# 24 mixed expert units instead of 25, and four context output tiles among them

### Which function is being tuned?

```python
# first block: 64 experts, 8 for each token, in float32
w = w / jnp.sum(w, axis=-1, keepdims=True) * ROUTED_SCALE
gates = jnp.sum(jax.nn.one_hot(eidx, N_EXPERTS) * w[..., None], axis=-2)
hg = jnp.einsum('cd,edf->cef', xc, w_eg)      # w_eg, w_eu: (64, 1024, 256)
hu = jnp.einsum('cd,edf->cef', xc, w_eu)
a = jax.nn.silu(hg) * hu * gch[..., None]
routed = jnp.einsum('cef,efd->cd', a, w_ed)   # w_ed: (64, 256, 1024)
...
# second block, for the latent tokens and for the 256 context tokens
z = h @ w_in
u, v, g_a, x_b, g_b = jnp.split(z, [A_W, 2 * A_W, 3 * A_W, 3 * A_W + B_W], axis=-1)
v = layer_norm(v, v_g).reshape(bsz, L // CHUNK, CHUNK, A_HEADS, A_HEAD_DIM)
sv = jnp.einsum('bnphc,hqp->bnqhc', v, s_w) + s_b.T[:, :, None]
y_a = u * sv.reshape(bsz, L, A_W) * jax.nn.silu(g_a)
f = jnp.real(jnp.fft.fft2(xb, axes=(1, 3), norm='ortho'))
y_b = f * jax.nn.silu(g_b)
return jnp.concatenate([y_a, y_b], axis=-1) @ w_out
```

### What was edited?

The units become 24. A new kind X holds three parts: 64 and 32 slots for one of the three fullest experts (96 in all) and 32 for one of the emptiest. 3 X, 13 P and 8 Q cover the 64 experts; the fourth fullest expert has 64 slots where it had 128, and rank 26 has 64 where it had 32. Four of the eight context output tiles become steps among the units. The first slab of context weights is loaded to a place of its own, outside the ring, where the sums are put later, right after the first block's output projection. TensorE reads the loop's trip count after the third last unit instead of after the last one.

```diff
-KINDS_OF_UNITS = "PQPPQSQPPQPPQPPQSQSPQSPPQ"
-FIRST_RANK = dict(S=0, P=4, Q=26)
+KINDS_OF_UNITS = "PQPQPPQPPQPQPPQPPPQPPPPQ"
+PARTS = dict(X=((64, 0, 0), (32, 0, 64), (32, 1, 0)), P=((64, 0, 0), (64, 1, 0)), Q=tuple((32, g, 0) for g in range(4)))
+LARGE = 3
...
+    pairs, quads, large, out = LARGE, LARGE + 24, 0, [("P", (E - 2, E - 1))]
     for k in KINDS_OF_UNITS[1:]:
+        if k == "P" and large < LARGE and len(out) > 3:
+            out.append(("X", (large, E - 3 - large)))
+            large += 1
...
-           + [("z", 10), ("z", 11), ("z", 14), ("z", 15), ("sp", 2), ("sp", 3), ("fold", 0)])
-AFTER_HALF = {(1 + n // 2, n % 2): step for n, step in enumerate(CONTEXT)}
+           + [("z", 10), ("z", 11), ("z", 14), ("z", 15), ("sp", 2), ("sp", 3), ("fold", 0), ("fold", 1)]
+           + [("o", d) for d in range(4)])
+AFTER_HALF = {(1 + n // 2, n % 2): step for n, step in enumerate(CONTEXT) if step != ("fold", 1)}
...
+        first_slab = ar(7504, SLAB, 8, 256)
...
+                if kind == "o":
+                    oabc(i, 7)
+                    return
...
-                    if i % 2 == 0:
+                    if i == 0:
+                        pe.wait_ge(S("first_in"), 16)
+                    elif i % 2 == 0:
                         held[kind] = take_slab(("ab", 2 + i // 2))[1]
+                    w = first_slab if i < 2 else eight(held[kind])
...
-                        for g in range(G):
-                            mm = mmul(o[W * g:W * g + W, :], xg[:, kk, W * g:W * g + W], w[g][:, k, :], start=(kk == 0), stop=(kk == KT - 1))
+                        for g, _, at, n_slots in parts:
+                            mm = mmul(o[at:at + n_slots, :], xg[:, kk, at:at + n_slots], w[g][:, k, :], start=(kk == 0), stop=(kk == KT - 1))
...
             for m in range(LAST + 1):
                 unit(m)
+                if m == LAST - 2:
+                    pe.wait_ge(S("listed"), 1)
+                    more = pe.value_load(more_i[0:1, 0:1], min_val=0, max_val=MORE // UN)
...
-            pe.wait_ge(S("listed"), 1)
-            more = pe.value_load(more_i[0:1, 0:1], min_val=0, max_val=MORE // UN)
...
-            oabc(0)
+            oabc(4, 4)
...
-            oabc(1)
-            oabc(2)
+            oabc(5, 1)
+            oabc(6, 2)
             rms_sums("sum3", 5, 256, squared="sq3")
-            for d in range(3, KT):
-                oabc(d)
+            oabc(7, 3)
...
+                if n >= RING and slab_end[n - RING] == ("wo", 7):
+                    done(sp, ("wo", 7))
+                    sp.dma_start(first_slab, slabs_d[slabs_at["ab"] + 2].rearrange("p (k c) -> p k c", k=8)).then_inc(S("first_in"), 16)
```

More of the change, by code:

```diff
@@ L45, with slots_of @@
 GSTEP = 3 * (E + 1) + 1
-SHAPES = dict(S=(1, 128), P=(2, 64), Q=(4, 32))
-KINDS_OF_UNITS = "PQPPQSQPPQPPQPPQSQSPQSPPQ"
-FIRST_RANK = dict(S=0, P=4, Q=26)
+KINDS_OF_UNITS = "PQPQPPQPPQPQPPQPPPQPPPPQ"
+PARTS = dict(X=((64, 0, 0), (32, 0, 64), (32, 1, 0)), P=((64, 0, 0), (64, 1, 0)), Q=tuple((32, g, 0) for g in range(4)))
+LARGE = 3
 def units():
-    at, out = dict(FIRST_RANK), [("P", E - UN)]
+    pairs, quads, large, out = LARGE, LARGE + 24, 0, [("P", (E - 2, E - 1))]
     for k in KINDS_OF_UNITS[1:]:
-        out.append((k, at[k]))
-        at[k] += SHAPES[k][0]
-    assert (at["S"], at["P"], at["Q"]) == (FIRST_RANK["P"], FIRST_RANK["Q"], E - UN)
+        if k == "P" and large < LARGE and len(out) > 3:
+            out.append(("X", (large, E - 3 - large)))
+            large += 1
+        elif k == "P":
+            out.append((k, (pairs, pairs + 1)))
+            pairs += 2
+        else:
+            out.append((k, tuple(range(quads, quads + 4))))
+            quads += 4
+    assert (pairs, quads, large) == (LARGE + 24, E - 2 - LARGE, LARGE)
+    return out
+def slots_of(kind):
+    at, out = 0, []
+    for w, g, place in PARTS[kind]:
+        out.append((g, place, at, w))
+        at += w
     return out
@@ L813, in expert_slabs, with oabc @@
             def expert_slabs(m, j):
-                kind, r = UNITS[m]
-                got = [take_slab(("exp", r + g, j)) for g in range(SHAPES[kind][0])]
+                got = [take_slab(("exp", r, j)) for r in UNITS[m][1]]
                 return [w.rearrange("p (k c) -> p k c", c=512) for w, _ in got], [n for _, n in got]
             held = {}
+            def oabc(d, b):
+                if d % 2 == 0:
+                    held["oab"] = take_slab(("oab", d // 2))[1]
+                n = held["oab"]
+                o = open_group(("oabc", d), b)
+                for j, k in enumerate((4, 5, 6, 7, 0, 1, 2, 3)):
+                    if d == 0:
+                        if k >= 4:
+                            done(pe, ("fbc", k - 4))
+                        else:
+                            pe.wait_ge(S("y_c"), k + 1)
+                    mm = mmul(o[:, 0:T], eight(n)[:, k, P * (d % 2):P * (d % 2) + P], y_c[:, k, :], start=(j == 0), stop=(j == KT - 1))
+                close_group(mm, ("oabc", d))
+                if d % 2:
+                    slab_end[n] = ("oabc", d)
             def context_step(m, half):
@@ L834, in context_step @@
                             h_tile("h3c", k)
-                        mm = mmul(o[:, 0:T], eight(held[kind])[:, k, P * (i % 2):P * (i % 2) + P], hT[:, k, T:2 * T],
+                        mm = mmul(o[:, 0:T], w[:, k, P * (i % 2):P * (i % 2) + P], hT[:, k, T:2 * T],
                                   start=(k == 0), stop=(k == KT - 1))
@@ L859, in context_step @@
                 close_group(mm, (kind + "c", i))
-                if kind in ("z", "v") and i % 2:
+                if kind in ("z", "v") and i % 2 and (kind, i) != ("z", 1):
                     slab_end[held[kind]] = (kind + "c", i)
             def unit(m):
-                kind, r = UNITS[m]
-                G, W = SHAPES[kind]
+                kind, ranks_of = UNITS[m]
+                parts = slots_of(kind)
                 o = open_group(("gu", m), 5)
@@ L882, in unit @@
                         for t in range(TT):
-                            for g in range(G):
-                                mm = mmul(og[W * g:W * g + W, 0:3], chosen[m % 2][:, t, W * g:W * g + W], g3[:, t, 3 * (r + g):3 * (r + g) + 3],
+                            for g, _, at, n_slots in parts:
+                                r = ranks_of[g]
+                                mm = mmul(og[at:at + n_slots, 0:3], chosen[m % 2][:, t, at:at + n_slots], g3[:, t, 3 * r:3 * r + 3],
                                           start=(t == 0), stop=(t == 1))
@@ L911, in unit @@
                     for f in range(2):
-                        for g in range(G):
-                            mm = mmul(o[W * g:W * g + W, :], aT[:, f, W * g:W * g + W], w[g][:, 2 * f + c, :], start=(f == 0), stop=(f == 1))
+                        for g, _, at, n_slots in parts:
+                            mm = mmul(o[at:at + n_slots, :], aT[:, f, at:at + n_slots], w[g][:, 2 * f + c, :], start=(f == 0), stop=(f == 1))
                     close_group(mm, ("y", m, c))
@@ L1955, in choose @@
             def choose(m):
[L1957 to L1962, removed]
+                kind, ranks_of = UNITS[m]
+                if kind == "X":
+                    for r, at, n_slots in ((ranks_of[0], 0, 96), (ranks_of[1], 96, 32)):
+                        src = ranked[:, :, r:r + 1]
+                        last = v.tensor_tensor(chosen[m % 2][:, :, at:at + n_slots], bc(cc("iota"), [0, 2], [1, n_slots]),
+                                               bc(src, [src.ap[1][0], 2], [0, n_slots]), ALU.is_equal)
+                else:
+                    G = len(ranks_of)
+                    W = P // G
+                    src = ranked[:, :, ranks_of[0]:ranks_of[0] + G] if m else first2
+                    last = v.tensor_tensor(chosen[m % 2].rearrange("p t (g w) -> p t g w", g=G), bc(cc("iota"), [0, 2], [0, G], [1, W]),
+                                           bc(src, [src.ap[1][0], 2], [1, G], [0, W]), ALU.is_equal)
+                last.then_inc(S("chosen_made"), 1)
             choose(0)
@@ L1995, in _, with context_residual @@
             choose(1)
+            def context_residual(d):
+                full(dve, ("oabc", d))
+                emptied(residual(("oabc", d), d, T, 2 * T, mod2[:, 16 + d, 1:2]), ("oabc", d))
             def context_out(m, half):
@@ L2001, in context_out @@
                     ada(3)
+                elif kind == "o":
+                    context_residual(i)
                 elif kind == "fb":
@@ L2121, in _ @@
                 emptied(v.tensor_copy(acc[:, b // 2, 512 * (b % 2):512 * (b % 2) + 512], bank[b][:, :]), ("sums", b))
[L2122 to L2126, removed]
+            context_residual(4)
             for g in range(4):
@@ L2138, in _ @@
             gains(0, 0)
-            context_residual(1)
-            context_residual(2)
+            context_residual(5)
+            context_residual(6)
             mean("n3", "sum3")
@@ L2144, in _ @@
```

(9 more changed lines are left out.)

### Where does the old version spend its time?

One profiled execution on the slowest core, in us unless ns is written; L12 is line 12 of the kernel. 1 busy time (PEld: TensorE's weight loads), 2 busy tenths in 40 slices (PEclk: granted clock), 3 DMA queues, 4 the chain that ended last, 5 costly groups with the idle time before them and its releaser, 6 DMA issues.

```text
span 1169.0 us, 17400 instructions
## 1 busy us (share of the span) xinstructions
PE 1114.5 (95%) x7064; PEld 754.5 (65%) x7064; DVE 413.2 (35%) x998; ACT 302.0 (26%) x640; POOL 53.5 (5%) x86
## 2 busy tenths in 40 slices
PE   5899999999999999999999999999699999999998
PEld 2787686688745446446555545354288888887567
DVE  0699655432623211221212132222241121340951
ACT  1223315501511211211221121122131221211951
POOL 0010202104000000000000000000000001100001
PEclk8899999999999999999999999999999999999999
DMA  9999448945699998999999999999954334230000
GB/s 386 384 403 393 159 151 331 420 157 202 243 369 393 388 422 341 408 411 402 394 383 422 390 420 420 409 422 389 408 226 144 132 121 144 73 144 1 1 1 36
DMA packets 47840, 334.42 MB, mean 286 GB/s; under 512 B 5360, under 2 KB 6736, under 8 KB 7568
## 3 DMA queue, kind: packets, MB, share of 16 engines
q1 hardware_dynamic: 45360, 327.96, 70.0%
q10 hardware_dynamic: 2176, 3.37, 0.8%
q0 software_dynamic: 224, 1.97, 0.4%
HBM read 332.23 MB, written 1.05 MB: 285 GB/s over the span
## 4 chain that ended last, share of the span: by engine, by line
PE 81%; DMA 12%; DVE 4%; SPq 1%; issue 1%; ACT 0%; ACTq 0%; DVEq 0%
PE bank L874 12%; PE bank L469 11%; DMA ring<-experts 9%; PE bank L913 6%; PE bank L1020 5%; PE bank L786 5%; PE bank L808 4%; PE bank L835 4%; PE bank L1121 2%; PE bank L696 2%; PE bank L995 2%; PE bank L1072 2%; PE bank L711 2%; PE bank L484 2%; PE bank L376 2%; DMA ring<-stream 2%
## 5 line engine op out<-in xcount | busy, mean ns | idle before, releaser
L874 PE MATMUL bank<-ring,arena 128*32 128x512 f32 (+2 forms) x1024 | 184.9, 610 | 17.3 <-DMA ring<-experts 17.0
L469 PE MATMUL bank<-hT,ring 128*128 128x256 f32 x704 | 157.0, 384 | 1.7 <-ACT hT L1304 1.7
L469 PEld LDWEIGHTS bank<-hT,ring 128*128 128x128 f32 x704 | 135.1, 193 | 22.7 <-issue 4.1
L874 PEld LDWEIGHTS bank<-ring,arena 128*32 128x32 f32 (+2 forms) x1024 | 58.1, 127 | 125.5 <-issue 125.4
L913 PE MATMUL bank<-ring,arena 128*32 128x512 f32 (+2 forms) x512 | 91.2, 597 | 4.0 <-DMA ring<-experts 4.0
L786 PE MATMUL bank<-arena 128*128 128x128 bf16 x1200 | 75.2, 219 | 0.3 <-ACT arena L1459 0.3
L786 PEld LDWEIGHTS bank<-arena 128*128 128x128 bf16 x1200 | 69.6, 98 | 9.1 <-issue 6.1
L2052 DVE TENSOR_TENSOR arena<-bank,arena 128x512 f32<-128x512 f32 x50 | 34.6, 692 | 97.9 <-ACT arena L1485 97.9
L808 PE MATMUL bank<-arena 128*128 128x512 bf16 x300 | 68.8, 379 | 0.0
L2040 DVE SCALAR_TENSOR_TENSOR arena<-bank,arena 128x256 f32<-128x256 f32 x25 | 12.1, 484 | 143.8 <-ACT arena L1478 138.0
L1459 ACT COPY arena<-bank 128x512 f32<-128x512 f32 x50 | 29.3, 586 | 125.8 <-PE bank L786 125.8
(11 more groups left out here) (366 smaller groups left out, 1427.9 us busy)
## 6 DMA issues: line engine op xcount, KB each, us to landing
ring<-experts SPq DMA_DIRECT2D x192, 1024.0 KB, 10.3
ring<-stream SPq DMA_DIRECT2D x119, 1024.0 KB, 9.4
arena<-consts POOLq DMA_DIRECT2D x1, 1664.0 KB, 12.8
resid<-x SPq DMA_DIRECT2D x1, 1024.0 KB, 5.1
resid<-ctx ACTq DMA_DIRECT2D x1, 1024.0 KB, 11.5
arena<-rpb ACTq DMA_DIRECT2D x2, 438.0 KB, 25.8
out<-arena SPq DMA_DIRECT2D x3, 256.0 KB, 2.3
cs<-consts ACTq DMA_DIRECT2D x1, 577.5 KB, 8.1
```

The costliest lines, as they stand in the source:

```text
L469: mm = mmul(o[:, 0:n_tok], w[:, k, t * P:(t + 1) * P], hT[:, k, 0:n_tok], start=(k == 0), stop=(k == KT - 1))
L874: mm = mmul(o[W * g:W * g + W, :], xg[:, kk, W * g:W * g + W], w[g][:, k, :], start=(kk == 0), stop=(kk == KT - 1))
```

### How long did it take before?

| | |
|---|---|
| time, median of 3 | 1171.49 us |
| time of the profiled execution | 1170.85 us |
| its span | 1169.0 us |
| PE busy | 1114.5 us, 95% |
| DVE busy | 413.2 us, 35% |
| ACT busy | 302.0 us, 26% |
| chain that ended last | PE 81%, DMA 12%, DVE 4% |
| in that chain, by line | gate and up L874 12%, DMA ring<-experts 9%, down L913 6% |
| granted clock in the 40 slices | 0.8 in the first two, then 0.9 or more |
| moved by DMA | 334.42 MB, mean 286 GB/s |

### Faster or slower?

Change in run time: +2.3%.

The kernel after takes 1199.99 us (median of 4 runs, 1196.29 to 1201.89), the kernel before 1172.23 us: a ratio of 1.0229 (95% interval 1.0189 to 1.0269), so it is slower by some 28 us. The profiled execution took 1198.6 us and has a span of 1196.7 us, beside 1169.0 us.

A forecast was written before the change was run, and what follows sets the result against it. The slab stream was taken to bound the units, and TensorE what follows. Tiles -14.5, a slab +2.5, the mix -3 and the early read -1 sum to -16, giving 1155.5 us, between 1149 and 1166.

The forecast's parts named there:

- The step that failed: In the units: an X unit should cost what a P does, as its three parts stand side by side.
- Four tiles and the earlier read of the trip count: Behind the last unit: four output tiles leave the path, 14.5 us less; reading the trip count ahead may give another 1 us.
- a slab more: In the units' load stream: two output slabs join, the first context slab leaves, so it grows by one slab, 2.5 us.
- evener mix: In the units: a more even mix of unit kinds lets fewer loads wait for a free slot, put at 3 us less.
- TensorE's work was to fall: In the units: the removed unit takes 16.8 us, four output tiles put 14.5 us back, so only about 2.5 us less.
- The claim that the slabs, not TensorE, set the end of the units: In the units: the stream of expert slabs sets when the last unit can finish; TensorE alone sets what follows.
- the other reading: In the units: should TensorE bound most, the removed 16.8 us come off but the tiles put theirs back; nearly the same end.
- The first context slab: Ahead of the units: its load leaves the slab stream for a time when the DMA is at 0.43.
- The named way to the other side: After the units: a full expert overflows its smaller room, the loop runs once, 1187 us; chance of slower 0.07.

### Why was the prediction wrong?

**What failed.** The prediction was 1155.5 us, by 16 us less than before, and the kernel became 28 us slower. The step that failed is that an X unit costs what a P does because its three parts stand side by side on TensorE. They do not. In the kernel after, each half of gate and up of an X unit took 7.98 to 8.01 us and its down 8.01 us, where units with parts of one size took 3.64. Three units with three such groups each cost 39 us more. With four parts of 32 slots in place of 64, 32 and 32, and nothing else changed, the groups took 3.64 us and the kernel 1158.8 us instead of 1200.0. That is the main cause of the measured outcome.

**How it costs.** A half of gate and up goes through 4 slices of the model width, and each matmul in float32 is two instructions in the trace. Two 64-slot parts, or four 32-slot parts, take 3.64 us for the 8 turns of a half, as long as 8 full matmul instructions of 128 slots in the kernel before (64 of these took 29.1 us). A half of an X unit took 8.0 us: 8 turns for the 64-slot part, 8 more for the two of 32, and 7 changes between the widths. With all matmuls of one width ahead of the other the half took 7.17 to 7.20 us with 1 change, and down 7.47 us with 3, where it had taken 8.01 with 7. Each change costs about 0.14 us by any pair of these, so 7 changes cost about 1 us of the 8.0, and the missing overlap the other 3.4 us of the loss. The Trainium skill, page "TensorEngine Tiling (Array Packing)", section "Tiling Modes", says: "Changing tiling mode (not just tile) drains the TensorE". The trace agrees: 0.14 us for each change between 64 and 32 columns, and never an overlap across one. The forecast had not asked whether the kernel before, which has units of equal parts and none that mixes 64 and 32, says anything about such a unit; it does not.

**The rest of the sum.** Freed of the mixed sizes, the change gains 1174.28 - 1158.8 = 15.5 us by the medians, close to the 16 forecast. That is in part luck: in the two profiled executions the terms are -15.5 us for the end, 4.0 for the units and 0.3 ahead of them, 11.2 us in all, and they did not come out as argued:

- Four tiles and the earlier read of the trip count were to take 14.5 + 1 us off the end. The stretch behind the last unit shrank from 330.47 to 315.01 us, by 15.5 us. Whether the read has a part in it is not shown: the gap of 2.7 us at that place is gone with the tiles moved, but with the tiles put back behind the units, and the read still early, a gap of 2.2 us stood two matmuls later, and that end took 331.84 us, no less than the 330.47 before.
- The units' stretch was to stay within half a microsecond (2.5 us for a slab more, 3 us back from an evener mix). With equal parts it grew from 517.05 to 521.01 us, 1.9 us of it more TensorE time and 2.1 us more idle. TensorE's work was to fall by 16.8 - 14.5 = 2.3 us instead. Of the 4.2 us between the two, 3.0 are matmuls at a lower granted clock behind waits: three halves took 6.51, 5.34 and 5.34 us instead of 3.64, where the kernel before had two, of 5.34 and 5.25. The 3 us for the evener mix were put in without a reason from the trace and did not come: the waits for expert slabs were 21.0 us before (the forecast read 21.3, with 0.3 us that were no slab waits) and 22.6 us with equal parts.
- The claim that the slabs, not TensorE, set the end of the units was too strong. With the tiles taken out of the units their stretch became 16.2 us shorter, nearly the 17.5 us of TensorE time that left it (14.5 of the tiles, and 2.9 because two and not three halves ran slowed). Against the kernel before, that kernel has 15.6 us less TensorE time in the units, and the stretch is 12.2 us shorter. So TensorE's time counts there for the most part, on top of 21 to 25 us of waits. In the kernel before 18.2 of its 21.0 us of waits stood ahead of matmuls with 32-slot parts, those of Q units; a Q unit takes twelve slabs where the ring holds nine, which may be why, but no run tests it. Elsewhere TensorE was the limit: from 440 to 460 us of the kernel before it was busy throughout, and the DMA share was 0.82. With the tiles left behind the units the change still gains 10.1 us by the medians (1174.28 - 1164.2). So the gain comes mostly from the rest of the change, the unit that is gone above all, and what the tiles give back behind the units they take for the most part among them; the prediction had these two the other way round, and named the other reading as one with nearly the same end.
- The first context slab cost nothing that shows. With it the first unit started at 324.8 us in the kernel after and at 321.8 us with equal parts, against 321.5 us before. The 3 us between the first two cannot come from it: its load was issued at 292.0 and at 289.0 us, so the lag stood already, and both programs do the same up to there. The granted clock between 100 and 200 us was 0.95 in the first and 0.98 in the other two.
- The named way to the other side, a run of the loop for experts with too many tokens, did not happen: 192 expert slabs were loaded, as before.

### What carries over to other kernels?

Matmuls of 64 and of 32 columns did not overlap on the array; those of one width did. A unit that needs 96 and 32 columns is best cut into four parts of 32: the repeated part costs nothing here (3.64 us for four as for two of 64), while 64, 32 and 32 cost 2.2 times as much. If widths must be mixed, run all matmuls of one width, then all of the other; that saves the changes (0.14 us each here), not the missing overlap.

Before an average DMA share of 0.98 is taken as the bound of a stage, ask what TensorE waited for in it: two limits that take turns add up, and TensorE time that is moved in or out then counts for the most part (16.2 of 17.5 us and 12.2 of 15.6 us here).

### What did the runs show of the hardware that was not expected?

The clock after a wait. The last unit's second half of gate and up has the same 32 matmuls in every kernel, but took 3.64 us before and 6.31 us after:

```profile
824.88 3.64 PE L874 MATMUL bank<-ring,arena 128*32 128x512 f32 x32 [3.04 <-DMA ring<-experts]
```
```profile
867.77 6.31 PE L914 MATMUL bank<-ring,arena 128*32 128x512 f32 x32 [4.34 <-DMA ring<-experts]
```

Stretches of the kernel before over the wait (3.04 us, ended at 824.88), then of the kernel after (4.34 us, ended at 867.77):

```profile
824.00:828.00 4.00, 3.12 (x32) 1.13 (x32) 0.00 (x0) 0.00 (x0) 0.00 (x0) 1.00 1.00 416
828.00:832.00 4.00, 3.54 (x24) 1.54 (x16) 0.90 (x3) 0.38 (x1) 0.00 (x0) 1.00 1.01 422
```
```profile
867.70:870.00 2.30, 2.23 (x12) 0.68 (x16) 0.00 (x0) 0.00 (x0) 0.00 (x0) 0.50 1.01 424
870.00:872.00 2.00, 2.00 (x12) 0.45 (x8) 0.00 (x0) 0.00 (x0) 0.00 (x0) 0.50 1.00 422
872.00:874.10 2.10, 2.08 (x16) 0.54 (x10) 0.00 (x0) 0.00 (x0) 0.00 (x0) 0.71 1.02 429
```

The granted clock stayed at 1.00 (2.4 GHz) after the 3.04 us without a matmul and stood at 0.50 (1.2 GHz) after the 4.34 us, and the matmuls behind took 2.7 us more. With four parts of 32 in the X units the same matmuls took 5.34 us behind a wait of 4.20 us. But the length of the wait alone does not decide it. In the kernel before, a half behind a wait of only 2.08 us took 5.34 us too, with the clock at 0.50 in its middle:

```profile
412.00 5.34 PE L874 MATMUL bank<-ring,arena 128*32 128x512 f32 x32 [2.08 <-DMA ring<-experts]
```
```profile
414.00:416.00 2.00, 2.00 (x16) 0.73 (x12) 0.00 (x0) 0.00 (x0) 0.00 (x0) 0.50 1.01 426
```

What decides it stays open. What it costs is shown: where the clock fell behind a wait for a slab, the 32 matmuls of a half took 5.01 to 6.51 us instead of 3.64.
